# Reordering the start-up of a fused decoder layer: the first vectors are turned as one block, two copies change engine, one wait and eight warm-up matmuls leave

## The chip, the cores and the metric

The kernel runs on one core of one Trainium2 chip. The metric is device microseconds for one execution; the table below gives the median of three runs. The page and the rows come from one further profiled execution. Engines are named as the profile names them: PE is TensorE (matmuls and transposes), DVE is VectorE, ACT is ScalarE, POOL is GpSimd, SP is SyncE (which issues most DMAs).

## What is computed

One layer of a decoder on 512 tokens of width 1024. The part that the change touches is the beginning: the normalised input `h`, the combined projection `h @ w_in`, the RMS norms of the heads' queries and keys, and the compressed keys and values of the NSA heads.

```python
h = rms_norm(x, attn_norm[i])
(mq, mk, mv, nsq, kc, vc, ksl, vsl, kwn, vwn, ngate, mgate) = jnp.split(h @ w_in[i], cuts, axis=-1)
q_a = rms_norm(to_heads(mq, MOBA_HEADS), moba_q_gain[i])
k_a = rms_norm(to_heads(mk, MOBA_HEADS), moba_k_gain[i])
y_a = moba_attention(q_a, k_a, to_heads(mv, MOBA_HEADS), tab_moba)
# compressed keys and values of the NSA branch
blk = (t[:, :, idx] + pos).reshape(B, G, nc, NSA_CMP_LEN * dh)
return jax.nn.gelu(blk @ w1) @ w2
# rest of the layer
g_a, g_b = jnp.split(jax.nn.sigmoid(mgate), 2, axis=-1)
x = x + (g_a * (y_a @ w_br_moba[i]) + g_b * (y_b @ w_br_nsa[i])) @ w_o[i]
u = causal_dwconv(rms_norm(x, ffn_norm[i]) @ w_up[i], conv_w[i], conv_b[i])
x = x + (jax.nn.gelu(u_act) * u_lin) @ w_down[i]
x = x + jax.nn.sigmoid(x @ w_ple_gate[i]) * (p[i] @ w_ple[i])
```

## The kernel before

**Each engine has its own program, written out by hand**, and runs it strictly in order. The programs meet only at semaphores: `pool.wait_ge(w_hi, k)` holds the whole POOL queue until the semaphore `w_hi` has reached k. So the order of the statements in a block is the order of the work.

**Products in three matmuls.** Every float32 operand is split into a rounded high part and a low part (the rest). A product is `high*high + high*low + low*high`, three matmuls at lines 1511, 1512 and 1513. Splitting costs a copy (the high part) and a subtraction (the low part).

**Units of the projection.** The columns of `w_in` are taken in units of up to 384 columns, `w` = 0 to 7; `project(w, tt)` multiplies unit `w` with the 128 tokens of tile `tt` (0 to 3), over eight slices `kt` of the inner dimension. All units share one weight buffer (`raw`, `Wh`, `Wl`). For units 1 and 2, DVE makes the high part of every slice (L1172) and the low part of the even ones (L1179), POOL the low part of the odd ones (L670); `split_unit` holds these. PE waits slice by slice for the low parts (`w_lo`). A slice can be split once PE has used the slice of the unit before (`w_used`). Unit 0 (280 columns) is split by ACT (high, L836) and POOL (low, L732).

**Gates.** `gate(j)` multiplies gate columns with `h`; `gate_high` and `gate_low` split their weights (L1190, L1195 and POOL L674).

**The start, on PE**, in order: warm-up matmuls on a tile of ones (`warm`, L1696), transposes of the constants, more warm-up, 32 transposes of the normalised input (`turn_input`, L1528, four to a slice `kt`), `project_first` (unit 0, tiles in pairs), `gate(0)`, four `turn_vector(0, x)` (L1563, four transposes each, of the vectors `qn` to be compressed), `project(1, 0..2)`, `compress(0)` (L1599), `project(1, 3)`, `gate(1)`, `compress(1)`, `project(2, 0)`, `compress_out` (L1610), two `turn_vector(1, x)`, `project(2, 1)`, two more `turn_vector(1, x)`, `turn_compressed_keys` (L1617), `project(2, 2)`, and then the attention loop, whose later steps hold the other units, gates and turns.

**The input.** DVE scales the rows of x by their norm in eight instructions (L1205, semaphore `h_nat`), PE turns them, ACT writes the high part `hTh` from PSUM (L946), DVE the low part `hTl` (L1210, semaphore `hT_lo`). There are six PSUM banks for the eight turned slices: `turn_input(6)` and `turn_input(7)` wait for the first and the second `hT_lo`.

**The first heads' norm.** After unit 1, ACT squares its columns (L852), DVE sums them (L1235), takes the reciprocal root (lines 1148 to 1156) and multiplies (L1243, `norm_first`; the semaphore `norm_done` counts its two halves). The products go into `qn`, which lies over the buffer that `compress(1)` reads, so L1243 waits for `cmp_hidden` 2, the end of `compress(1)`. `turn_vector(1, x)` turns the result into PSUM bank 1 or 4 by turns; ACT writes the high part (`vec_high`, L875), DVE the low part (`vec_low`, L1269 and L1272, semaphore `vec_lo`), and the third and the fourth `turn_vector(1, x)` wait for `vec_lo` 1 and 2, since a bank has to be free.

**The compressed keys.** After `compress_out`, DVE normalises them in a chain of small instructions (L1344 to L1350, semaphore `kcn_done`), PE turns them, ACT and DVE split them.

## Time and profile before

| what | value |
| --- | --- |
| median of three runs | 929.18 us (928.06 to 931.38) |
| the profiled execution's own time | 928.06 us |
| its span in the profile | 926.0 us |
| PE busy | 888.6 us, 96% of the span |
| DVE, ACT, POOL busy | 426.5, 411.1, 434.7 us |
| the chain that ended last | PE 82%, DVE 7%, POOL 3%, ACT 3%, issue 3%, DMA 1% |

The span runs from the first to the last instruction of the profiled execution; the time adds 2.1 us around it. Times in the rows are microseconds from the start of the span. In a timeline, "x8" is a row that stands for eight instructions in a row, and the bracket says how long the engine had been idle before, and which instruction released it. A duration holds an instruction's waiting for its operands' ports, too, so that two rows of the same instruction can differ.

### The profile page before, as it was taken

How to read it: one execution, taken by the hardware profiler on the slowest of the kernel's cores; microseconds unless marked ns; L12 is line 12 of the kernel's file. 1: busy time of each engine (PE TensorE's matmuls, PEld its weight loads, DVE VectorE, ACT ScalarE, POOL GpSimd, SP SyncE). 2: the span in 40 equal slices, each digit the busy share in tenths (PEclk: the TensorE clock that was granted, in tenths of full speed). 3: DMA queues.
4: the chain of work that ended last, by engine and by line, in shares of the span. 5: the costliest groups of instructions: out<-in, count | busy, mean ns of one | idle time of the engine just before them, and what ended most of it. 6: DMA issues, size and time to landing. Idle time of an engine off the chain costs nothing.

```text
span 926.0 us, 13400 instructions
## 1 busy us (share of the span) xinstructions
PE 888.6 (96%) x4601; PEld 766.5 (83%) x4601; DVE 426.5 (46%) x961; ACT 411.1 (44%) x893; POOL 434.7 (47%) x557
## 2 busy tenths in 40 slices
PE   8999899998999799999999999999999999999998
PEld 8898798897899678787788788888888888888886
DVE  5445756866756545545412644444444440021124
ACT  5224554654746354644344454444444442232321
POOL 4841653554533433655363374444444445454350
PEclk9999999999999899999999999999999999999999
DMA  6835323333121034436543453333333333332213
GB/s 205 183 97 151 101 67 95 89 68 95 46 58 47 14 91 133 139 127 228 183 143 91 137 160 93 101 93 101 91 92 96 98 97 108 101 92 91 91 58 136
DMA packets 101365, 99.33 MB, mean 107 GB/s; under 512 B 15956, under 2 KB 76084, under 8 KB 101300
## 3 DMA queue, kind: packets, MB, share of 16 engines
q1 hardware_dynamic: 101247, 98.48, 36.4%
q8 instruction: 38, 0.62, 0.3%
q14 instruction: 27, 0.22, 0.1%
q10 hardware_dynamic: 53, 0.01, 0.0%
HBM read 87.58 MB, written 10.88 MB: 106 GB/s over the span
## 4 chain that ended last, share of the span: by engine, by line
PE 82%; DVE 7%; POOL 3%; ACT 3%; issue 3%; DMA 1%; SPq 0%; ACTq 0%; DVEq 0%; POOLq 0%
PE banks L1511 25%; PE banks L1513 24%; PE banks L1512 24%; PE banks L1662 2%; PE banks L1642 1%; PE banks L1641 1%; DVE plain_arena L1263 1%; PE banks L1571 1%; DVE split_arena L1282 1%; PE banks L1599 1%; ACT split_arena L1008 1%; DMA plain_arena<-gates 1%; DVE split_arena L1195 1%; DVE plain_arena L1296 1%; DMA plain_arena<-in_conv_w_dram 1%
## 5 line engine op out<-in xcount | busy, mean ns | idle before, releaser
L1511 PE MATMUL banks<-split_arena 128*128 128x512 f32 (+4 forms) x1228 | 464.5, 378 | 16.6 <-POOL split_arena L670 7.2
L1513 PE MATMUL banks<-split_arena 128*128 128x512 f32 (+4 forms) x1228 | 454.6, 370 | 0.0
L1512 PE MATMUL banks<-split_arena 128*128 128x512 f32 (+4 forms) x1228 | 454.3, 370 | 0.0
L694 POOL TENSOR_TENSOR split_arena<-plain_arena,split_arena 128x512 fp32r<-128x512 f32 x184 | 241.3, 1324 | 254.1 <-ACT split_arena L936 234.8
L1511 PEld LDWEIGHTS banks<-split_arena 128*128 128x128 f32 x1228 | 231.6, 189 | 56.1 <-POOL split_arena L670 8.6
L1513 PEld LDWEIGHTS banks<-split_arena 128*128 128x128 f32 x1228 | 231.6, 189 | 35.5
L1512 PEld LDWEIGHTS banks<-split_arena 128*128 128x128 f32 x1228 | 231.9, 189 | 32.0
L936 ACT ACTIVATE split_arena<-plain_arena 128x512 fp32r<-128x512 f32 x184 | 113.0, 628 | 192.5 <-PE banks L1513 178.8
L1469 DVE SCALAR_TENSOR_TENSOR plain_arena<-banks,plain_arena 128x511 f32<-128x511 f32 x44 | 32.7, 743 | 133.2 <-ACT plain_arena L1048 133.2
L895 ACT ACTIVATE plain_arena<-plain_arena 128x128 f32<-128x128 f32 (+1 forms) x96 | 54.0, 562 | 65.0 <-DVE plain_arena L1296 64.6
L709 POOL TENSOR_SCALAR plain_arena<-plain_arena 128x128 f32<-128x128 f32 (+1 forms) x64 | 40.7, 636 | 72.8 <-DVE plain_arena L1313 72.6
L1296 DVE CUSTOM_DVE_ANT_0 plain_arena<-banks,plain_arena 128x128 f32<-128x128 f32 (+1 forms) x96 | 46.7, 487 | 51.0 <-PE banks L1642 50.3
L920 ACT ACTIVATE split_arena<-banks 128x128 fp32r<-128x128 f32 (+1 forms) x96 | 41.4, 431 | 64.2 <-PE banks L1662 55.4
L1331 DVE TENSOR_TENSOR split_arena<-banks,split_arena 128x128 fp32r<-128x128 f32 (+1 forms) x96 | 46.2, 482 | 16.4 <-ACT split_arena L920 15.0
L1662 PE MATMUL banks<-plain_arena 128*128 128x128 f32 x240 | 43.3, 279 | 6.9 <-POOL plain_arena L709 4.7
L1487 DVE TENSOR_TENSOR plain_arena<-banks,plain_arena 128x512 f32<-128x512 f32 x8 | 5.0, 684 | 86.5 <-PE banks L1513 86.5
L674 POOL TENSOR_TENSOR split_arena<-plain_arena,split_arena 128x512 fp32r<-128x512 f32 x16 | 27.7, 1733 | 33.3 <-DVE split_arena L1190 21.2
L670 POOL TENSOR_TENSOR split_arena<-plain_arena,split_arena 128x384 fp32r<-128x384 f32 (+1 forms) x28 | 31.3, 1123 | 21.8 <-ACT split_arena L836 12.3
L1048 ACT ACTIVATE plain_arena<-banks,plain_arena 128x512 f32<-128x512 f32 x44 | 30.7, 778 | 22.0 <-PE banks L1513 22.0
L706 POOL TENSOR_SCALAR plain_arena<-plain_arena 128x128 f32<-128x128 f32 (+3 forms) x32 | 17.7, 552 | 46.4 <-DVE plain_arena L1313 46.4
L1662 PEld LDWEIGHTS banks<-plain_arena 128*128 128x128 f32 x240 | 28.6, 142 | 10.0 <-POOL plain_arena L709 7.0
L1471 DVE SCALAR_TENSOR_TENSOR plain_arena<-banks,plain_arena 128x510 f32<-128x510 f32 x44 | 32.9, 749 | 1.5
(170 smaller groups left out, 822.9 us busy)
## 6 DMA issues: line engine op xcount, KB each, us to landing
plain_arena<-in_w_up_dram SPq DMA_DIRECT2D x88, 256.0 KB, 3.1
plain_arena<-in_w_down_dram SPq DMA_DIRECT2D x44, 256.0 KB, 2.6
plain_arena<-in_w_in_dram SPq DMA_DIRECT2D x18, 512.0 KB, 4.5
plain_arena<-in_w_in_dram SPq DMA_DIRECT2D x32, 192.0 KB, 4.2
plain_arena<-in_x_dram SPq DMA_DIRECT2D x8, 512.0 KB, 5.4
gates<-plain_arena SPq DMA_DIRECT2D x16, 256.0 KB, 2.0
plain_arena<-skew SPq DMA_DIRECT2D x16, 256.0 KB, 4.1
plain_arena<-gates SPq DMA_DIRECT2D x16, 256.0 KB, 4.1
```

The source lines that it names most:

```text
L694: pool.tensor_tensor(W2l[:, c % RING, :], raw2[:, c % RING, :], W2h[:, c % RING, :].bitcast(F32), ALU.subtract).then_inc(w2_lo, 1)
L709: pool.tensor_scalar(p_, p_, r, gsig[:, s["i"], h:h + 1], ALU.mult, ALU.mult).then_inc(scaled, 1)
L895: nc.scalar.activation(prob[:, t % 4, 0:nk], prob[:, t % 4, 0:nk], ACT.Exp, bias=mneg[:, t % 4:t % 4 + 1], scale=-1.0, accum_out=rsum[:, t ...
L920: nc.scalar.activation(PTh[:, s["u"] % 2, 0:i + 1, P * i:P * (i + 1)], PS[:, 4 + t % 2, 0:P * (i + 1)].rearrange("p (j q) -> p j q", j=i + ...
L936: nc.scalar.activation(W2h[:, c % RING, :], raw2[:, c % RING, :], ACT.Copy).then_inc(w2_hi, 1)
L1296: nc.vector.tensor_tensor_reduce(out=prob[:, t % 4, 0:nk], in0=PS[:, 2 + t % 2, 0:nk], in1=strip[:, n % 2, e, S - nk:S], scale=1.0, scalar ...
L1331: nc.vector.tensor_tensor(PTl[:, s["u"] % 2, 0:i + 1, P * i:P * (i + 1)], PS[:, 4 + t % 2, 0:P * (i + 1)].rearrange("p (j q) -> p j q", j= ...
L1471: nc.vector.scalar_tensor_tensor(out=dst[:, f % 2, 2:S], in0=PS[:, b, 0:S - 2], scalar=cst[:, CONVW + col:CONVW + 1 + col], in1=dst[:, f % ...
L1511: nc.tensor.matmul(o, ah, bh, start=first, stop=False)
L1512: nc.tensor.matmul(o, ah, bl, start=False, stop=False)
L1513: return nc.tensor.matmul(o, al, bh, start=False, stop=last)
L1662: ins = nc.tensor.transpose(PS[:, 4 + t % 2, P * j:P * (j + 1)], prob[:, t % 4, P * j:P * (j + 1)], ident)
```

## The change

Seven edits, all before the attention loop:

1. POOL's low parts of unit 0 no longer wait for `h_nat` 8, the end of DVE's scaling of the input; they wait for their high parts alone.
2. The second warm-up has 8 matmuls in place of 16.
3. The two copies of tiles 2 and 3 of unit 0 into `qn`, which ACT made from PSUM (L951), are made by DVE from the copy in SBUF (`qkv`), between the two halves of `split_unit(1)`; `dup_act` becomes `dup_dve`.
4. On DVE, the two small instructions on `gsig` stand ahead of the four copies `tcmp` instead of behind them.
5. On PE, all four `turn_vector(1, x)` stand ahead of `project(2, 0)`; `compress_out` stays behind it, with its result in bank 4 in place of bank 7, and waits for `vec_lo` 4.
6. On DVE, `norm_first` and `vec_low` stand ahead of `split_unit(2)`, which is cut in two halves by the last two `vec_low`; `gate_high(2)` and `gate_low(2)` move ahead of the compressed keys. On ACT the four `vec_high` stand ahead of `take_proj(2, 0)`, and `take_proj(2, 1)` moves behind the compressed values.
7. On POOL, `v_low(1)` stands ahead of its half of `split_unit(2)`. Two waits for the compressed values move from `gate(2)` to the first turn of probabilities.

```diff
         def up_bank(u):
...
-        cmp_bank = {"hidden": 2, "out": 7, "turned": 5}
+        cmp_bank = {"hidden": 2, "out": 4, "turned": 5}
...
-            pool.wait_ge(h_nat, 2 * NT)
             for kt in range(KT):
                 pool.wait_ge(w_hi, kt + 1)
...
+            v_low(1)
             split_unit(2, range(KT))
-            v_low(1)
             split_gate(2)
...
             for tt in range(NT):
-                if tt >= 2:
-                    act.wait_ge(proj_filled, tt + 1)
-                    for a in range(2):
-                        ins = nc.scalar.activation(qn[:, tt, :, a * DH:(a + 1) * DH],
-                                                   PS[:, proj_bank(0, tt), 0:256].rearrange("p (v c) -> p v c", v=4), ACT.Copy)
-                    if tt == 3:
-                        ins.then_inc(dup_act, 1)
                 take_proj(0, tt)
...
-            for tt in range(2):
-                take_proj(2, tt)
-                vec_high(2 * tt)
-                vec_high(2 * tt + 1)
+            for x in range(4):
+                vec_high(x)
+            take_proj(2, 0)
             act.wait_ge(cmp_out, 1)
...
             ins.then_inc(vc_hi, 1)
+            take_proj(2, 1)
             act.wait_ge(cmp_turned, 1)
...
-            split_unit(1, range(KT))
-            for x in range(4):
-
-                dve.wait_ge(tcmp_a, x + 1)
-                nc.vector.tensor_copy(tcmp[DH:P, x, 0:S - 1], PS[DH:P, vec_bank(0, x), 1:S]).then_inc(tcmp_b, 1)
+            split_unit(1, range(4))
+            for tt in range(2, NT):
+                dve.wait_ge(qkv_done, tt + 1)
+                for a in range(2):
+                    ins = nc.vector.tensor_copy(qn[:, tt, :, a * DH:(a + 1) * DH], qkv[:, tt, 0:256].rearrange("p (v c) -> p v c", v=4))
+            ins.then_inc(dup_dve, 1)
+            split_unit(1, range(4, KT))
+
             dve.wait_ge(gsig_tanh, 1)
...
-            split_unit(2, range(KT))
             norm_first()
             vec_low(0)
             vec_low(1)
+            split_unit(2, range(4))
+            vec_low(2)
+            vec_low(3)
+            split_unit(2, range(4, KT))
+            gate_high(2)
+            gate_low(2)
 
             dve.wait_ge(cmp_out, 1)
...
-            vec_low(2)
-            vec_low(3)
-            gate_high(2)
-            gate_low(2)
             dve.wait_ge(vc_hi, 1)
...
-                pe.wait_ge(gate_tanh, 2)
+                pe.wait_ge(vec_lo, 4)
...
             warm(20)
             turn_consts()
-            warm(16)
+            warm(8)
...
             gate(1)
             compress(1)
+            for x in range(4):
+                turn_vector(1, x)
             project(2, 0)
             compress_out()
-            turn_vector(1, 0)
-            turn_vector(1, 1)
             project(2, 1)
-            turn_vector(1, 2)
-            turn_vector(1, 3)
             turn_compressed_keys()
             project(2, 2)
```

**POOL, at the start of the kernel**, from its last memsets to the split of the first gate. Names are tiles, `w_hi`, `h_nat` and `g_hi` semaphores; `x7` is seven instructions in a row. Before:

```order
L662 MEMSET split_arena 128x64 x2
L663 MEMSET plain_arena 16x512
L664 MEMSET plain_arena 16x128
L732 TENSOR_TENSOR split_arena<-plain_arena,split_arena 128x280 [waits w_hi,h_nat]
L732 TENSOR_TENSOR split_arena<-plain_arena,split_arena 128x280 [waits w_hi] x7
L674 TENSOR_TENSOR split_arena<-plain_arena,split_arena 128x512 [waits g_hi]
```

And now:

```order
L662 MEMSET split_arena 128x64 x2
L663 MEMSET plain_arena 16x512
L664 MEMSET plain_arena 16x128
L731 TENSOR_TENSOR split_arena<-plain_arena,split_arena 128x280 [waits w_hi] x8
L674 TENSOR_TENSOR split_arena<-plain_arena,split_arena 128x512 [waits g_hi]
```

Nothing moves, but the first of the eight subtractions has lost its wait for DVE.

**DVE, from the gate split ahead of unit 2 to the vectors' low parts.** Before, the twelve instructions of `split_unit(2)` (L1172 and L1179; the first three of them here) come ahead of the norm:

```order
L1190 CAST split_arena<-plain_arena 128x1024 [waits gate_filled,graw_in]
L1195 TENSOR_TENSOR split_arena<-plain_arena,split_arena 128x512 [waits g_hi]
L1172 CAST split_arena<-plain_arena 128x384 [waits w_used,raw_in0]
L1172 CAST split_arena<-plain_arena 128x384 [waits w_used,raw_in1]
L1179 TENSOR_TENSOR split_arena<-plain_arena,split_arena 128x384 [waits w_hi]
```

Now they stand behind the norm and the first two low parts (the row on L1242 is L1243 of before, L1268 and L1271 are L1269 and L1272, L1164 and L1171 are L1172 and L1179):

```order
L1242 TENSOR_TENSOR plain_arena<-plain_arena 128x8x64 [waits cmp_hidden,dve_chain]
L1242 TENSOR_TENSOR plain_arena<-plain_arena 128x8x64 x3
L1268 SCALAR_TENSOR_TENSOR split_arena<-banks,plain_arena,split_arena 64x512 [waits vec_hi]
L1271 SCALAR_TENSOR_TENSOR split_arena<-banks,plain_arena,split_arena 128x512 [waits vec_hi]
L1164 CAST split_arena<-plain_arena 128x384 [waits w_used,raw_in0]
L1164 CAST split_arena<-plain_arena 128x384 [waits w_used,raw_in1]
L1171 TENSOR_TENSOR split_arena<-plain_arena,split_arena 128x384 [waits w_hi]
L1164 CAST split_arena<-plain_arena 128x384 [waits w_used,raw_in2]
L1164 CAST split_arena<-plain_arena 128x384 [waits w_used,raw_in3]
L1171 TENSOR_TENSOR split_arena<-plain_arena,split_arena 128x384 [waits w_hi]
L1268 SCALAR_TENSOR_TENSOR split_arena<-banks,plain_arena,split_arena 64x512 [waits vec_hi]
```

The weights of unit 2 have moved behind a wait for `cmp_hidden`.

**PE, behind `compress(1)`.** Before, `project(2, 0)` follows at once:

```order
L1599 MATMUL banks<-plain_arena 128x62 [waits hT_lo,bp_done,w1k_in]
L1599 MATMUL banks<-plain_arena 128x62 x15
L1511 MATMUL banks<-split_arena 128x384 [waits hT_lo,w_lo_even,qkv_done]
L1512 MATMUL banks<-split_arena 128x384
L1513 MATMUL banks<-split_arena 128x384
```

Now four blocks of transposes stand between the two:

```order
L1597 MATMUL banks<-plain_arena 128x62 x15
L1563 MATMUL banks<-plain_arena 128x128 [waits norm_done,tcmp_b]
L1563 MATMUL banks<-plain_arena 128x128 x3
L1563 MATMUL banks<-plain_arena 128x128 [waits norm_done,tcmp_b]
L1563 MATMUL banks<-plain_arena 128x128 x3
L1563 MATMUL banks<-plain_arena 128x128 [waits norm_done,vec_lo]
L1563 MATMUL banks<-plain_arena 128x128 x3
L1563 MATMUL banks<-plain_arena 128x128 [waits norm_done,vec_lo]
L1563 MATMUL banks<-plain_arena 128x128 x3
L1511 MATMUL banks<-split_arena 128x384 [waits hT_lo,w_lo_even,qkv_done]
```

They wait for DVE's norm and for its first low parts.

## Rows read from the trace of the kernel before

**Rows 1.** The page's first part: busy time of each engine.

```profile
PE 888.6 (96%) x4601; PEld 766.5 (83%) x4601; DVE 426.5 (46%) x961; ACT 411.1 (44%) x893; POOL 434.7 (47%) x557
```

**Rows 2.** Timeline of PE, start: start, duration, line, tiles, count, idle before.

```profile
11.27 3.84 PE L1696 MATMUL banks<-plain_arena 128*128 128x128 f32 x32
14.94 3.67 PE L1528 MATMUL banks<-plain_arena 128*128 128x128 f32 x32
18.37 0.38 PE L1511 MATMUL banks<-split_arena 128*128 128x280 f32 x1
```

**Rows 3.** Timelines of DVE, POOL and ACT in the same stretch.

```profile
12.87 3.26 DVE L1205 TENSOR_SCALAR plain_arena<-plain_arena 128x512 f32<-128x512 f32 x8
16.49 1.41 DVE L1210 SCALAR_TENSOR_TENSOR split_arena<-banks,plain_arena,split_arena 128x512 fp32r<-128x512 f32 x2 [0.36 <-ACT split_arena L946]
16.21 6.03 POOL L732 TENSOR_TENSOR split_arena<-plain_arena,split_arena 128x280 fp32r<-128x280 f32 x8 [11.67 <-DVE plain_arena L1205]
11.77 1.42 ACT L836 ACTIVATE split_arena<-plain_arena 128x280 fp32r<-128x280 f32 x4 [1.32 <-DMA plain_arena<-in_w_in_dram]
15.64 4.74 ACT L946 ACTIVATE split_arena<-banks,plain_arena 128x512 fp32r<-128x512 f32 x8 [0.34 <-PE banks L1528]
```

**Rows 4.** Timelines of DVE and POOL from 518 us, both with work queued.

```profile
518.17 0.69 DVE L1460 TENSOR_TENSOR split_arena<-plain_arena,split_arena 128x512 fp32r<-128x512 f32 x1
518.89 1.88 DVE L1455 SCALAR_TENSOR_TENSOR plain_arena<-plain_arena 128x512 f32<-128x512 f32 x1
520.69 1.78 DVE L1460 TENSOR_TENSOR split_arena<-plain_arena,split_arena 128x512 fp32r<-128x512 f32 x1
518.93 4.68 POOL L694 TENSOR_TENSOR split_arena<-plain_arena,split_arena 128x512 fp32r<-128x512 f32 x3 [19.32 <-DVE split_arena L1460]
```

**Rows 5.** Timelines of DVE and POOL from 57 us: unit 2 is split.

```profile
57.93 1.17 DVE L1172 CAST split_arena<-plain_arena 128x384 fp32r<-128x384 f32 x1
57.62 1.26 POOL L670 TENSOR_TENSOR split_arena<-plain_arena,split_arena 128x384 fp32r<-128x384 f32 x1 [7.81 <-DVE split_arena L1172]
59.45 1.26 POOL L670 TENSOR_TENSOR split_arena<-plain_arena,split_arena 128x384 fp32r<-128x384 f32 x1 [0.56 <-DVE split_arena L1172]
```

**Rows 6.** Groups by form, 24 to 40 us: count, busy us, mean ns, idle.

```profile
L1172 DVE CAST split_arena<-plain_arena 128x384 fp32r<-128x384 f32 x8 | 2.9, 361 | 4.1 <-PE banks L1513 4.1
...
L670 POOL TENSOR_TENSOR split_arena<-plain_arena,split_arena 128x384 fp32r<-128x384 f32 x4 | 3.9, 994 | 0.0
```

**Rows 7.** Timelines of DVE and PE, 37 to 40 us: the first turned vectors.

```profile
37.97 1.30 DVE L1220 COPY plain_arena<-banks 64x511 f32<-64x511 f32 x2 [5.42 <-ACT plain_arena L960]
38.72 1.26 PE L1563 MATMUL banks<-plain_arena 128*128 128x128 f32 x8 [0.97 <-DVE plain_arena L1220]
```

**Rows 8.** Timeline of PE from 69 us: unit 2 and what stands between.

```profile
69.01 0.42 PE L1511 MATMUL banks<-split_arena 128*128 128x384 f32 x1
...
73.35 0.63 PE L1610 MATMUL banks<-plain_arena 128*31 128x64 f32 x8
73.92 1.09 PE L1563 MATMUL banks<-plain_arena 128*128 128x128 f32 x8
...
80.58 0.30 PE L1617 MATMUL banks<-plain_arena 31*128 31x31 f32 x2 [0.53 <-DVE plain_arena L1350]
```

**Rows 9.** Timelines of DVE and ACT, 69 to 77 us: the first heads' vectors.

```profile
69.30 1.29 DVE L1243 TENSOR_TENSOR plain_arena<-plain_arena 128x512 f32<-128x512 f32 x2 [1.34 <-PE banks L1599]
75.33 0.76 DVE L1269 SCALAR_TENSOR_TENSOR split_arena<-banks,plain_arena,split_arena 64x512 fp32r<-64x512 f32 x1 [3.54 <-ACT split_arena L875]
77.09 0.28 DVE L1346 TENSOR_TENSOR plain_arena<-plain_arena 31x128 f32<-31x128 f32 x1
74.61 1.27 ACT L875 ACTIVATE split_arena<-banks,plain_arena 128x512 fp32r<-128x512 f32 x2 [0.66 <-PE banks L1563]
```

**Rows 10.** Timeline of PE, 302 to 308 us: its longest wait.

```profile
307.46 0.90 PE L1662 MATMUL banks<-plain_arena 128*128 128x128 f32 x3 [4.67 <-POOL plain_arena L709]
```

**Rows 11.** A stretch: length; PE, PEld, DVE, ACT, POOL busy; PEclk; DMA.

```profile
307.50:310.50 3.00, 3.00 (x11) 2.60 (x12) 0.56 (x1) 0.98 (x3) 1.09 (x2) 0.50 0.00 0
```

More of the change, by code:

```diff
@@ L314, in layer @@
         w_used, gate_filled = sem("w_used"), sem("gate_filled")
-        dup_pool, dup_act = sem("dup_pool"), sem("dup_act")
+        dup_pool, dup_dve = sem("dup_pool"), sem("dup_dve")
         qkv_done = sem("qkv_done")
@@ L824, in take_proj @@
                     act.wait_ge(dup_pool, 1)
-                    act.wait_ge(dup_act, 1)
+                    act.wait_ge(dup_dve, 1)
                     act.wait_ge(gsig_tanh, 1)
@@ L1215, in _ @@
             gate_low(0)
-            split_unit(1, range(KT))
+            split_unit(1, range(4))
[5 more added lines that the diff above has]
+            split_unit(1, range(4, KT))
+            dve.wait_ge(gsig_tanh, 1)
+            link(nc.vector.tensor_scalar(gsig, gsig, 0.5, 0.5, ALU.mult, ALU.add))
+            nc.vector.memset(gsig[0:CMP_LEN - 1, 0, 0:HN], 0.0)
             for x in range(4):
@@ L1220, in _ @@
                 nc.vector.tensor_copy(tcmp[DH:P, x, 0:S - 1], PS[DH:P, vec_bank(0, x), 1:S]).then_inc(tcmp_b, 1)
-            dve.wait_ge(gsig_tanh, 1)
-            link(nc.vector.tensor_scalar(gsig, gsig, 0.5, 0.5, ALU.mult, ALU.add))
-            nc.vector.memset(gsig[0:CMP_LEN - 1, 0, 0:HN], 0.0)
             gate_high(1)
@@ L1558, in turn_vector @@
                     pe.wait_ge(dup_pool, 1)
-                    pe.wait_ge(dup_act, 1)
+                    pe.wait_ge(dup_dve, 1)
                 else:
@@ L1651, in turn_probs @@
                 if t == 0:
-                    pe.wait_ge(vec_lo, 4)
+                    pe.wait_ge(vc_lo, 1)
                 if t == 1:
```

2 lines of the change are left out of this document (removed).

## The prediction

> **What bounds the kernel now.** I read four views in this order. The page's busy times first: PE works in 96% of the span, DVE, ACT and POOL in less than half each [rows 1]. The first reading is therefore that a microsecond taken from the other engines is worth nothing unless PE waits for it, and one that makes PE wait is paid in full. The change touches the first 85 us only, so the second view is PE's timeline there, and the third the timelines of the engines that it waits for. PE has little idle time in this part: 0.97 us for DVE's copies at 38.72 [rows 7] and 0.53 us for the compressed keys at 80.58 [rows 8]. That is the most that a new order could win there, beside warm-up. The fourth view is of places where DVE and POOL both have work queued, since the change puts such pairs together.
>
> **The warm-up (edit 2).** Sixteen warm matmuls are 32 instructions and take PE from 11.27 to the first transpose at 14.94 [rows 2]. Eight fewer free (14.94 − 11.27) / 2 = 1.8 us. They are not on the path. `turn_input(7)` needs the second low part of the input, which DVE ends at 16.49 + 1.41 = 17.90 [rows 3]; its four transposes are the last of 32 that took 3.67 us, so they began near 18.0, and unit 0 followed at 18.37 [rows 2]. PE was already at the heels of DVE. What can be won is DVE's idle 0.36 us ahead of L1210, which hangs on ACT's 0.34 us wait for the first transposes [rows 3]: 0.3 us, if DVE is not late for another reason.
>
> **The lost wait (edit 1).** It is. POOL's eight subtractions on unit 0 started at 16.21, after an idle time of 11.67 us that DVE's L1205 ended [rows 3]. Without the wait the first starts with its high part, one of four that ACT makes from 11.77 in 1.42 us [rows 3]: at about 12.2. So POOL works through the whole of L1205, which begins at 12.87. What the two do to each other when both have a queue is in the trace [rows 4]: DVE instructions that take 0.69 us alone take 1.88 and 1.78, and start 1.80 apart, while POOL gets through three in 4.68. They alternate, one of each, and each waits for the other's to end. A copy of the fast kind, SBUF to SBUF, does the same [rows 5, 6]: 1.17 us beside a POOL subtraction that ends at 58.88, 0.36 us on average elsewhere. L1205 reads and writes SBUF and covers 512 elements in 3.26 / 8 = 0.41 us [rows 3], the pace of that copy.
>
> The Trainium skill states this as a rule (SBUF — State Buffer, section "Who interferes with whom"): DVE and GpSimd share a pair of SBUF ports, and the one that starts first holds it for its whole instruction; it counts `tensor_scalar` among the instructions that take the pair. By it L1205 is blocked, which no row of this trace shows for this instruction; without the rule one might hope that only casts and two-input instructions suffer, and the term below would be zero.
>
> The price: one turn of each takes 1.80 us [rows 4] where the two alone would need 0.69 and 1.24 to 1.29; so a turn costs about the sum less 0.15. For a POOL subtraction of 280 columns (6.03 / 8 = 0.75) and an L1205 (0.41) that is 1.0 us. Eight turns from 12.2 end at 20.2, and L1210 starts there in place of 16.49: **+3.7 us**. Everything behind hangs on it: `turn_input(7)` by two low parts, unit 0 by that. POOL comes out 2 us earlier and wins nothing with it, as its next work, the gate, waits for DVE. Bounds: −0.3 if the two do not touch, +4.4 if each turn costs the plain sum, 1.16, and no turn overlaps.
>
> **The two copies (edits 3 and 4).** ACT's four copies were no one's bound, because PE went on with `gate(0)` without a wait; their going is worth nothing. DVE's four are at most 4 × 0.36 [rows 6] = 1.4 us. DVE was idle for 5.42 us ahead of the `tcmp` copies [rows 7]. Into that gap go these 1.4, and half of `split_unit(1)`, four casts and two subtractions (4 × 0.36 + 2 × 0.55 = 2.5), for which I take 0.55, a bit over half of POOL's row. That leaves 1.5 us for blocking by POOL, whose L670 takes 0.99 each [rows 6] in the same stretch. I take 0; if two more turns are lost, PE's wait of 0.97 us [rows 7] grows by up to 0.5.
>
> **The vectors ahead of unit 2 (edits 5 to 7).** This is the largest term. Times here are those of before, to which the 3.7 is added at the end. PE ends `compress(1)` shortly ahead of 69.3: before, unit 2 starts at 69.01 with its weights long split, and DVE's L1243, which had waited 1.34 us for `compress(1)`, starts at 69.30 and makes a half in 1.29 [rows 9], behind PE's back. Now PE waits for it.
> - `turn_vector(1, 0)` starts at 70.6, ACT's high part 0.69 later (74.61 against 73.92 [rows 8, 9]) at 71.3, and ends at 71.95; DVE, free of its second half at 71.8, makes low parts 1 and 2 (0.76 each) until 73.5. The last `turn_vector` ends near 74.1.
> - Only then does DVE begin to split unit 2. Before, that happened from 57 to 64 us, beside PE's unit 1. Now the splits are queued behind L1243's wait for `cmp_hidden`, and DVE stands still in its place. A pair of slices took 59.45 − 57.62 = 1.83 us, DVE and POOL blocking each other [rows 5]. Four pairs are 7.3, less what of the first DVE alone needs, and the two low parts in the middle add 2 × 0.7 = 1.4. From 73.5: the first slice is ready at 74.6, the last (POOL's) at 73.5 + 7.3 + 1.4 − 0.6 = 81.6.
> - `project(2, 0)` took 73.35 − 69.01 = 4.3 us [rows 8]; now it follows the slices and ends at 81.6 + 0.6 = 82.2. `compress_out` takes 0.57 (73.92 − 73.35 [rows 8]), `project(2, 1)` 4.3: 87.1. The keys are ready when DVE has done the gate's split (0.7 twice, and a POOL subtraction in its way) and the chain that took 80.58 − 77.09 = 3.5 [rows 8, 9]: 83.8 + 3.5 = 87.3. So L1617 starts at 87.3 and not at 80.58: **+6.7 us**. From there `project(2, 2)` and the loop follow as before.
> Bounds: without any blocking a pair costs DVE 0.36 × 2 + 0.55 = 1.3, and the term is 6.7 − 4 × 0.5 = 4.7; with the keys' chain blocked by the gate's subtraction for longer, 8. Nothing gives it back: from the keys on, PE, DVE and ACT have the same work as before, and the loop's first steps wait for unit 2's last tile and what is made of it. The two moved waits for the compressed values and bank 4 are reached later than their signals.
>
> **The sum.** 3.7 + 0 + 6.7 = 10.4 us on the profiled execution's 928.06 gives 938.5. The median of the runs is 1.1 above that execution, well inside the range.
>
> **The rivals.** *The clock falls.* After an idle time of 4.67 us [rows 10], PE's granted clock is 0.50, 1.2 GHz, for the 3 us from 307.5 [rows 11]; half of these are lost, some 1.5 to 1.7 us each time. The new waits are each shorter, but PE has only 32 transposes to do from 13.1 to 22, and is less than half busy from 69 to 82. For it: transposes are thin work. Against it: the short gaps elsewhere did not do it. One or two falls: 940 to 942. The Trainium skill (TensorE: Matmul & The Clock Gate, section "Part 4: PE-mode transpose") says that transposes do not count as work for the gate; by it the first stretch would fall, where the 32 transposes of before, right behind warm matmuls, cannot tell.
>
> *POOL does not slow L1205*, either since the lock stays with DVE from one L1205 to the next or since this instruction needs one port only. Then the first term is −0.3: 928.06 − 0.3 + 6.7 = 934.5. The alternation [rows 4] speaks against the first, the pace of L1205 against the second.
>
> *The second term is small*, since the slices come faster than I think: 4.7 in place of 6.7, and without the first term: 928.06 − 0.3 + 4.7 = 932.5.
>
> *Faster.* With the first vectors done ahead of unit 2, all queues stand further ahead of PE when the loop begins, and the loop's waits shrink. The dearest is the one of 4.67 us for POOL's L709, with the fall of the clock behind it [rows 10, 11]: 4.7 + 1.6 = 6.3. It needs POOL and DVE to be early, so they must not block each other: L1205 gives −0.3, and unit 2 starts at 74.6 and runs through, with L1617 at 74.6 + 4.3 + 0.6 + 4.3 = 83.8 and a second term of +3.2. Sum −3.4: 924.7. The point from which it decides is a pair of slices in about 1.1 us, PE's pace. A pair takes 1.83 [rows 5], and the wait at 302.8 lies 200 us behind the change, with POOL's own queue as its cause, so I give it little.
>
> **How the numbers follow.** My forecast (both terms, clock as before, 936.5 to 940): 0.60. One or two falls of the clock on top (940 to 943): 0.15. No blocking of L1205 (934 to 936): 0.14. Both small (931.5 to 934): 0.06. Faster: 0.02, and about the same, by something that no row shows: 0.03. The range leaves out the last two, most of the one before them and the top of the second: 933.5 to 942.5. A change of 0.3% (2.8 us) is about what a measurement of this kernel can tell. Faster 0.02, same 0.04, slower 0.94.
>
> **What will show it.** Right: the eight L1205 take about 8 us in place of 3.26, with POOL's subtractions between them; unit 0's first matmul stands near 22; PE idles about 1.3 us ahead of `turn_vector(1, 0)`; the slices of `project(2, 0)` have gaps that DVE's low parts and POOL's L670 end; the keys' transposes (L1617 of before) stand near 91. Wrong: L1205 still in 3.3 us; unit 2 without gaps; or a loop that is shorter than before by more than a microsecond.

## The result, and the profile after

The changed kernel takes **943.78 us** (median of 5 runs, 942.12 to 945.08). The kernel before, run beside it, takes 928.52 (5 runs, 928.06 to 931.38). The ratio is 1.0152, with an interval of [1.0132, 1.0174] (it is not the quotient of the two medians, which is 1.0164). The profiled execution took 943.29 us with a span of 941.3, 15.2 us more than before. The forecast was 938.5 and its range ended at 942.5, so the sign was right and the size was not.

Busy times first, from the page of the changed kernel:

```profile
PE 894.5 (95%) x4585; PEld 769.2 (82%) x4585; DVE 438.2 (47%) x965; ACT 410.6 (44%) x889; POOL 434.4 (46%) x557
```

Against [rows 1] PE has 16 instructions fewer and is busy 5.9 us longer. PE has no new work, so part of the loss is matmuls that ran slower. The rest is waiting.

**The start.** Timelines of the changed kernel, DVE, then POOL, then PE (start, duration, engine, line, operation, tiles, count; in brackets the idle time before and what released it):

```profile
12.09 0.16 DVE L1140 TENSOR_TENSOR plain_arena<-plain_arena 128x4 f32<-128x4 f32 x1
12.28 0.69 DVE L1141 SCALAR_TENSOR_TENSOR plain_arena<-plain_arena 128x4 f32<-128x4 f32 x1
13.01 0.70 DVE L1142 SCALAR_TENSOR_TENSOR plain_arena<-plain_arena 128x4 f32<-128x4 f32 x1
...
15.95 4.77 DVE L1197 TENSOR_SCALAR plain_arena<-plain_arena 128x512 f32<-128x512 f32 x8
20.64 5.65 DVE L1202 SCALAR_TENSOR_TENSOR split_arena<-banks,plain_arena,split_arena 128x512 fp32r<-128x512 f32 x8
```

```profile
12.18 6.28 POOL L731 TENSOR_TENSOR split_arena<-plain_arena,split_arena 128x280 fp32r<-128x280 f32 x8 [7.63 <-ACT split_arena L835]
```

```profile
17.06 0.45 PE L1528 MATMUL banks<-plain_arena 128*128 128x128 f32 x1 [3.07 <-DVE plain_arena L1197]
...
23.65 0.37 PE L1511 MATMUL banks<-split_arena 128*128 128x280 f32 x1
```

POOL starts at 12.18, as worked out. But DVE is then still in the square root of the norm, and its tiny instructions of 128 x 4 elements go from 0.16 to 0.70 us each, five of them, in step with POOL's. That is 5 x 0.54 = 2.7 us ahead of the scaling. The scaling itself (L1197) takes 4.77 us in place of 3.26 [rows 3]; POOL has some three of its eight subtractions left when it begins. DVE's low parts (L1202) start at 20.64 in place of 16.49: +4.15. Not all of this is POOL's: the root's first instruction starts at 10.88, before at 10.48, ahead of any of POOL's subtractions. Counted from there, DVE needs 9.76 us to its first low part in place of 6.01, so the blocking costs 3.75. Unit 0 starts at 23.65 in place of 18.37: +5.28. The further 1.1 us are on PE, which needs 3.01 us from DVE's first low part to unit 0 in place of 1.88: its granted clock is 0.50 in this stretch (below).

**The first turned vectors.** Timelines of DVE, POOL and PE:

```profile
34.45 0.47 DVE L1164 CAST split_arena<-plain_arena 128x384 fp32r<-128x384 f32 x1 [0.27 <-DMA plain_arena<-in_w_in_dram]
34.84 2.40 DVE L1171 TENSOR_TENSOR split_arena<-plain_arena,split_arena 128x384 fp32r<-128x384 f32 x1
37.16 3.78 DVE L1212 COPY plain_arena<-plain_arena 128x256 f32<-128x256 f32 x4
...
43.67 0.99 DVE L1217 TENSOR_SCALAR plain_arena<-plain_arena 128x96 f32<-128x96 f32 x1
```

```profile
29.12 7.72 POOL L737 TENSOR_SCALAR plain_arena<-plain_arena 16x1 f32<-16x1 f32 x32
36.80 1.78 POOL L743 COPY plain_arena<-plain_arena 128x256 f32<-128x256 f32 x4
38.56 2.02 POOL L670 TENSOR_TENSOR split_arena<-plain_arena,split_arena 128x384 fp32r<-128x384 f32 x2
```

```profile
41.47 1.03 PE L1563 MATMUL banks<-plain_arena 128*128 128x128 f32 x8
45.55 1.73 PE L1563 MATMUL banks<-plain_arena 128*128 128x128 f32 x8 [3.05 <-DVE plain_arena L1222]
```

DVE's four copies take 3.78 us in place of the 1.4 that I set, one subtraction 2.40 in place of 0.55, and the small `gsig` instruction 0.99 in place of 0.21. PE waits 3.05 us where it waited 0.97 [rows 7].

**Unit 2.** Timelines of PE, DVE and POOL:

```profile
79.03 1.07 PE L1563 MATMUL banks<-plain_arena 128*128 128x128 f32 x8 [1.55 <-DVE plain_arena L1242]
81.24 1.97 PE L1563 MATMUL banks<-plain_arena 128*128 128x128 f32 x8 [1.13 <-DVE split_arena L1268]
83.07 0.66 PE L1511 MATMUL banks<-split_arena 128*128 128x384 f32 x1
...
87.41 0.45 PE L1511 MATMUL banks<-split_arena 128*128 128x384 f32 x1 [0.30 <-DVE split_arena L1171]
...
90.82 0.63 PE L1608 MATMUL banks<-plain_arena 128*31 128x64 f32 x8
...
95.82 0.31 PE L1615 MATMUL banks<-plain_arena 31*128 31x31 f32 x2
```

```profile
82.89 1.43 DVE L1164 CAST split_arena<-plain_arena 128x384 fp32r<-128x384 f32 x2
...
88.63 0.55 DVE L1171 TENSOR_TENSOR split_arena<-plain_arena,split_arena 128x384 fp32r<-128x384 f32 x1
```

```profile
88.79 1.25 POOL L670 TENSOR_TENSOR split_arena<-plain_arena,split_arena 128x384 fp32r<-128x384 f32 x1 [0.56 <-DVE split_arena L1164]
```

This is the forecast's picture: a wait for the norm, then slices at DVE's pace, then the keys. The last slice, POOL's, is done at 90.04; the forecast's 81.6, moved by this run's +8.29 at this place, is 89.9.

**The clock.** Stretches of the changed kernel (length; busy time and instructions of PE, PEld, DVE, ACT, POOL; PEclk; DMA):

```profile
16.00:20.00 4.00, 2.13 (x7) 1.36 (x8) 4.00 (x7) 0.24 (x1) 2.46 (x3) 0.50 0.00 0
37.00:41.00 4.00, 4.00 (x19) 3.30 (x18) 4.00 (x6) 0.00 (x0) 3.58 (x6) 1.00 0.67 84
46.00:49.00 3.00, 3.00 (x13) 2.87 (x13) 1.82 (x4) 1.66 (x3) 0.00 (x0) 0.50 0.00 0
...
80.50:86.50 6.00, 5.26 (x19) 4.93 (x20) 5.90 (x11) 1.84 (x3) 2.50 (x2) 0.50 0.50 142
```

PE runs at 1.2 GHz in three stretches before the loop where it ran at 2.4 before. The first begins at 11.7, in the warm-up and ahead of POOL's first subtraction, so edit 1 does not start it; four traces of the experiments below without edit 1 have a fall there too, which ends by 15.7. In the changed kernel it lasts until 21.9, over the transposes, which now come with gaps. The one from 46 us follows the wait of 3.05. It adds 0.4 us to the turned vectors (45.55 to 46.93, before 38.72 to 39.74) and slows the matmuls of `project(1)`: from its start to `compress(0)` 13.66 us, before 12.56. The third, over unit 2, hides behind DVE, which is busy for 5.90 of these 6.00 us and without a gap until the slices are made.

**Where the 15.2 us arise**, by the start of PE's steps in the two traces:

| step | before | after | later by | new here |
| --- | --- | --- | --- | --- |
| unit 0 | 18.37 | 23.65 | 5.28 | +5.28 |
| first pair of turned vectors | 36.71 | 41.47 | 4.76 | -0.52 |
| `project(1, 0)` | 39.74 | 46.93 | 7.19 | +2.43 |
| `compress(0)` | 52.30 | 60.59 | 8.29 | +1.10 |
| `compress(1)` | 65.52 | 73.81 | 8.29 | 0 |
| keys' transposes | 80.58 | 95.82 | 15.24 | +6.95 |
| end of the span | 926.0 | 941.3 | 15.3 | +0.1 |

The forecast had 3.7 in the first two rows, 0 in the next two, 6.7 in the keys' row, and 0 in the last.

### The profile page after: what moved, and what is told of

Read it like the earlier page. It is cut to its first block, busy times and chain, and to the rows that moved or that the text cites. A ratio compares the mean times of both kernels' runs of the same rounds, so it can differ in the third digit from the quotient of the medians.

```text
span 941.3 us, 13367 instructions
## 1 busy us (share of the span) xinstructions
PE 894.5 (95%) x4585; PEld 769.2 (82%) x4585; DVE 438.2 (47%) x965; ACT 410.6 (44%) x889; POOL 434.4 (46%) x557
## 3 DMA queue, kind: packets, MB, share of 16 engines
HBM read 87.58 MB, written 10.88 MB: 105 GB/s over the span
## 4 chain that ended last, share of the span: by engine, by line
PE 79%; DVE 9%; POOL 3%; issue 3%; ACT 3%; DMA 2%; SPq 1%; DVEq 0%; ACTq 0%; POOLq 0%
PE banks L1511 24%; PE banks L1512 23%; PE banks L1513 23%; PE banks L1660 2%; PE banks L1640 1%; PE banks L1639 1%; DVE plain_arena L1262 1%; PE banks L1571 1%; DVE split_arena L1281 1%; DMA plain_arena<-in_x_dram 1%; PE banks L1597 1%; DMA plain_arena<-in_w_in_dram 1%; POOL split_arena L670 1%; ACT split_arena L1000 1%; DVE split_arena L1187 1%
## 5 line engine op out<-in xcount | busy, mean ns | idle before, releaser
L670 POOL TENSOR_TENSOR split_arena<-plain_arena,split_arena 128x384 fp32r<-128x384 f32 (+1 forms) x28 | 31.9, 1141 | 26.9 <-DVE split_arena L1164 14.6
```

The lines of the kernel that those rows point to most:

```text
L670: pool.tensor_tensor(Wl[:, kt, 0:c], raw[:, kt, 0:c], Wh[:, kt, 0:c].bitcast(F32), ALU.subtract).then_inc(w_lo[1], 1)
```

## Experiments

Medians and ratios are against the kernel before on the same chip. "Keys" is the start of the keys' transposes in the run's trace, "rest" the span from there to the end (before: 80.58 and 845.4; after: 95.82 and 845.5), "mean clock" the mean granted clock of that traced execution. The kernel before itself came out between 928.52 and 930.74 from one group of runs to the next, so across groups the ratios compare better than the medians. Each diff stands for the edits that it names.

### One edit taken back from the changed kernel

The first takes back edit 1:

```diff
+            pool.wait_ge(h_nat, 2 * NT)
             for kt in range(KT):
```

> The changed kernel with edit 1 undone: POOL again waits for the end of DVE's scaling of the input before it subtracts on unit 0. Theory 1 (the two engines block each other, which cost the start 5.3 us in all, of which some 1.1 through PE's clock): the eight scalings take 3.3 us again, unit 0 starts near 18.3 in place of 23.65, the time falls by 5 to 6.5 us to about 938. Rival (too little warm-up, so that a slow PE clock in the transposes makes the loss): unit 0 still starts beyond 21, the time falls by less than 2.5 us.

The second takes back edits 3 and 4:

```diff
-            split_unit(1, range(4))
-            for tt in range(2, NT):
...
+            split_unit(1, range(KT))
```

> The changed kernel with edits 3 and 4 undone: ACT makes the two copies of unit 0 into qn again, and DVE's small instructions on gsig stand behind its tcmp copies. Theory 1 (DVE, held up by POOL's copies and subtractions, comes 2.1 us late to the tcmp copies, and the longer wait of 3.05 us lets PE's clock fall for 3.4 us, which costs 1.1 more): PE's wait ahead of the third turned vector is near 1 us again, the time falls by 2 to 3.3 us. Rival (that wait comes from the late start of unit 0 and would be there with ACT's copies too): the time stays within 0.7 us.

The third takes back edits 5 to 7:

```diff
-            for x in range(4):
-                turn_vector(1, x)
             project(2, 0)
```

> The changed kernel with edits 5 to 7 undone: project(2, 0) directly behind compress(1), and the split of unit 2 ahead of the norm on DVE. Theory 1 (DVE splits unit 2 too late for PE, 6.9 us): the time falls by 6.5 to 7.5 us, and project(2, 0) has no gap. Rival (the loop's first steps gain from the early vectors and give part back): it falls by less than 5 us, and the stretch from the keys' transposes to the tenth step is longer than in the changed kernel.

The fourth takes back edit 2:

```diff
-            warm(8)
+            warm(16)
```

> The changed kernel with 16 warm-up matmuls again in place of 8. Theory 1 (PE has spare time there; the first transposes wait for the blocked DVE): the warm-up ends near 15, unit 0 starts at 22.5 to 23.7, the time falls by 0 to 1.3 us (the more, if the clock does not fall in the transposes). Rival (the short warm-up lets the clock fall and that is most of the loss at the start): the time falls by 3 us or more.

| after, without | median | ratio | keys | rest | mean clock |
| --- | --- | --- | --- | --- | --- |
| edit 1 | 942.81 | 1.0123 [1.0091, 1.0155] | 92.28 | 849.5 | 0.981 |
| edits 3, 4 | 939.94 | 1.0107 [1.0077, 1.0138] | 91.56 | 845.1 | 0.990 |
| edits 5 to 7 | 936.14 | 1.0061 [1.0038, 1.0084] | 87.63 | 848.8 | 0.987 |
| edit 2 | 943.22 | 1.0143 [1.0115, 1.0171] | 94.51 | 845.1 | 0.989 |

Edits 5 to 7 are the dearest, as expected (7.6 us by the medians, 8.5 by the ratios). Two misses: edits 3 and 4 are worth 3.8 us (4.2 by the ratios), and edit 1 only 1.0 (2.7 by the ratios, whose intervals overlap). Its trace explains this. Unit 0 is back at 18.38, but PE now waits longer for the vectors, and the keys come only 3.5 us earlier. DVE and PE without edit 1:

```profile
30.99 4.83 DVE L1213 COPY plain_arena<-plain_arena 128x256 f32<-128x256 f32 x4 [1.47 <-ACT plain_arena L831]
```

```profile
41.23 1.97 PE L1564 MATMUL banks<-plain_arena 128*128 128x128 f32 x8 [4.00 <-DVE plain_arena L1223]
```

Behind the keys 4.0 us are lost again: PE's clock falls at 118 us (for 6.8) and at 227 (3.4), where neither the trace of before nor that of the changed kernel has a fall. The time of one kernel's executions follows the clock: 943.92 and 943.50 at a mean of 0.981, 942.12 at 0.985, 938.44 at 0.990.

### One edit alone on the kernel before

The same four parts, each put into the kernel before: edit 1; edits 3 and 4; edits 5 to 7; edit 2.

> The kernel before with edit 1 alone: POOL no longer waits for the end of DVE's scaling of the input. Theory 1 (POOL's subtractions hold up DVE's root and scaling): unit 0 starts 3.7 to 5 us later than 18.37, and the time rises by 3.7 to 6 us. Rival (the loss needs the short warm-up too): unit 0 starts less than 2 us later.

> The kernel before with edits 3 and 4 alone: DVE makes two copies of unit 0 into qn between the halves of its split of unit 1. Theory 1 (DVE's copies, casts and subtractions are held up by POOL and end after the turned vectors are there): PE waits 3 to 4 us ahead of the third turned vector in place of 0.97, the time rises by 2 to 3 us, more by up to 4 where the clock falls after the wait. Rival (this was an effect of the shifted start): the wait stays under 1.5 us and the time within 0.7 us.

> The kernel before with edits 5 to 7 alone. Theory 1: from compress(1) to the keys' transposes 22.0 us in place of 15.07, the time rises by 6.9 us, more by 1 to 3 if the clock falls in the half-idle stretch and after. Rival (DVE's late start is made up in the loop): it rises by less than 5 us.

> The kernel before with edit 2 alone: 8 warm-up matmuls in place of 16 behind the constants. Theory 1 (PE is bound there by DVE's low parts of the input): unit 0 starts 0 to 0.3 us earlier and the time stays within 1 us. Rival (PE's clock falls in the transposes for lack of work ahead of them): unit 0 starts 1 to 3 us later.

| before, with | median | ratio | keys later by | rest |
| --- | --- | --- | --- | --- |
| edit 1 | 932.24 | 1.0047 [1.0025, 1.0069] | 4.2 | 845.5 |
| edits 3, 4 | 932.95 | 1.0045 [1.0030, 1.0060] | 5.2 | 845.5 |
| edits 5 to 7 | 938.13 | 1.0100 [1.0085, 1.0115] | 6.0 | 848.7 |
| edit 2 | 929.88 | 1.0006 [0.9990, 1.0022] | 0.5 | 846.3 |

The delays of the keys add up: 4.2 + 5.2 + 6.0 + 0.5 = 15.9, against 15.24 with all edits at once. (The 5.2 hold 1.5 of a fall in the warm-up, ahead of unit 0, which edits 3 and 4 do not touch; they themselves cost 3.7 there. So one trace places the keys to about a microsecond: in the trace of the later low parts below, where nothing ahead of 200 us is changed, they come 0.95 later than before.) The times do not, since they hold falls of the clock behind the keys that come and go. Two of them make the third row's rest 3.3 us longer. Such a fall needs nothing of the change. These are stretches around a wait of PE for POOL's L670, first in the kernel before (1.75 us, until 107.31), then in the one with edits 5 to 7 alone (1.74 us, until 113.29):

```profile
102.00:106.00 4.00, 2.32 (x11) 1.25 (x9) 2.21 (x2) 3.29 (x7) 4.00 (x6) 1.00 0.35 91
106.00:109.00 3.00, 1.69 (x10) 1.69 (x11) 2.97 (x7) 0.82 (x3) 1.63 (x2) 1.00 0.39 87
109.00:113.00 4.00, 3.92 (x26) 3.56 (x25) 2.74 (x8) 2.35 (x7) 0.48 (x1) 1.00 0.77 225
```

```profile
108.00:112.00 4.00, 2.32 (x11) 1.25 (x9) 2.21 (x2) 3.28 (x7) 4.00 (x6) 1.00 0.36 93
112.00:115.00 3.00, 1.71 (x5) 1.72 (x6) 2.97 (x7) 0.84 (x3) 1.60 (x2) 0.54 0.41 92
115.00:119.00 4.00, 4.00 (x16) 3.81 (x16) 0.66 (x2) 0.56 (x2) 0.00 (x0) 0.50 0.74 221
```

The work ahead of the wait is the same to the instruction (first rows), and so is the wait. One keeps 2.4 GHz and the other drops to 1.2: 16 matmuls in 4 us in place of 26. All 18 traces have this wait, with 1.74 or 1.75 us, and seven of them have a fall at it. One of the seven is the trace of the later low parts (clock 0.57 for the 3 us from 106.91), whose program up to there is that of the kernel before.

### What makes edits 5 to 7 and edit 1 dear

The changed kernel, but DVE splits unit 2 ahead of the norm; PE's new order stays:

```diff
+            split_unit(2, range(KT))
             norm_first()
             vec_low(0)
             vec_low(1)
-            split_unit(2, range(4))
             vec_low(2)
             vec_low(3)
-            split_unit(2, range(4, KT))
```

> The changed kernel, but DVE splits unit 2 ahead of the norm again, as before; PE's new order stays. Theory 1 (two costs of about the same size: PE waits for the turned vectors, and then for the slices of unit 2): project(2, 0) runs without gaps, from compress(1) to the keys' transposes 18.5 us (22.0 in the changed kernel, 15.07 before), the time falls by 3.3 us against the changed kernel. Rival (the late split is the whole loss): 15 to 16 us, the time falls by 6 us or more.

The keys come at 92.79, 19.9 us behind `compress(1)` (72.85), against 22.0 in the changed kernel and 15.1 before; 941.48 us, 1.0134 [1.0110, 1.0157]. I expected 18.5. Of the 6.95 us of edits 5 to 7, 4.9 stay with the weights split in time. PE still waits 1.55 and 0.72 us for norm and low parts, and its clock falls at 78.4 for 6.8 us:

```profile
78.07 1.62 PE L1562 MATMUL banks<-plain_arena 128*128 128x128 f32 x8 [1.55 <-DVE plain_arena L1242]
80.41 1.97 PE L1562 MATMUL banks<-plain_arena 128*128 128x128 f32 x8 [0.72 <-DVE split_arena L1268]
```

The fall is the larger part of the 4.9. `project(2, 0)` has no gaps here and takes 5.83 us (82.03 to 87.86) in place of 4.34 [rows 8], and the turned vectors take about 1.3 us longer: 2.8. The two waits are 2.3, less the 0.53 for the keys that is gone. With the weights split late, as in the changed kernel, such a fall hides behind DVE. So the late split is worth 2.1 us as long as the clock falls; without the fall it would be about 5 (6.95 - 2.3 + 0.5), an estimate that no run tests.

The kernel before with edit 1, its scaling cut into 511 columns and 1:

```diff
-                    nc.vector.tensor_scalar(part, part, st[:, 80 + tt:81 + tt], None, ALU.mult).then_inc(h_nat, 1)
+                    nc.vector.tensor_scalar(part[:, 0:511], part[:, 0:511], st[:, 80 + tt:81 + tt], None, ALU.mult)
+                    nc.vector.tensor_scalar(part[:, 511:512], part[:, 511:512], st[:, 80 + tt:81 + tt], None, ALU.mult).then_inc(h_nat, 1)
```

> The kernel before with edit 1, and each of DVE's eight scalings cut into 511 columns and one column. Theory 1 (the scaling of 512 columns takes DVE's second SBUF port, which POOL's subtractions hold; one of 511 runs on one port): each pair takes 0.7 to 0.8 us in all, slower alone than 0.41 but without being held up; the subtractions of POOL take 0.77 as alone; DVE's root, whose instructions read two operands, is held up as in f1. Unit 0 starts near 22, within 1 us of f1. Rival (POOL holds up every DVE instruction on SBUF): each takes 1 us and more, and unit 0 starts 2 us later than in f1.

```profile
15.19 0.87 DVE L1204 TENSOR_SCALAR plain_arena<-plain_arena 128x511 f32<-128x511 f32 x1
15.98 0.20 DVE L1205 TENSOR_SCALAR plain_arena<-plain_arena 128x1 f32<-128x1 f32 x1
...
19.25 0.20 DVE L1205 TENSOR_SCALAR plain_arena<-plain_arena 128x1 f32<-128x1 f32 x1
19.37 0.47 DVE L1204 TENSOR_SCALAR plain_arena<-plain_arena 128x511 f32<-128x511 f32 x1
```

A width of 511 is blocked like one of 512 (0.87 beside POOL, 0.47 behind it), so an odd width does not escape. 933.31 us, 1.0061 [1.0039, 1.0084], the same as edit 1 alone within the intervals. This trace keeps 2.4 GHz in the start, the only one of the eight with edit 1 that does: from 14.50 to 21.75 PE has nothing but the input's transposes to do, and its clock stays at 1.00. Unit 0 stands at 21.75 in place of 23.06 with edit 1 alone. Of these 1.3 us DVE has 0.8, as its low parts start at 19.89 in place of 20.67; the clock has 0.5.

### What makes edits 3 and 4 dear

The first of three variants of the kernel before with edits 3 and 4 makes the copies from PSUM:

```diff
-                    ins = nc.vector.tensor_copy(qn[:, tt, :, a * DH:(a + 1) * DH], qkv[:, tt, 0:256].rearrange("p (v c) -> p v c", v=4))
+                    ins = nc.vector.tensor_copy(qn[:, tt, :, a * DH:(a + 1) * DH], PS[:, proj_bank(0, tt), 0:256].rearrange("p (v c) -> p v c", v=4))
```

> The kernel before with edits 3 and 4 alone, but DVE's two copies read PSUM in place of SBUF, behind the same waits. Theory 1 (a DVE instruction is held up by POOL only if it reads SBUF on two ports or reads two SBUF operands): the four copies take 0.3 to 0.45 us each in place of 1.1 to 2.2, the casts and subtractions behind them are held up as before, PE's wait ahead of the third turned vector shrinks from 3.4 us to under 1.5. Rival (any DVE instruction that writes SBUF is held up): the copies take over 1 us as with SBUF.

```profile
30.83 1.42 DVE L1213 COPY plain_arena<-banks 128x256 f32<-128x256 f32 x4 [2.34 <-ACT plain_arena L831]
32.16 1.63 DVE L1165 CAST split_arena<-plain_arena 128x384 fp32r<-128x384 f32 x2
33.72 2.70 DVE L1172 TENSOR_TENSOR split_arena<-plain_arena,split_arena 128x384 fp32r<-128x384 f32 x1
```

The copies are no longer blocked (four in 1.42 us), but the wait stays, 2.92 us: the subtraction behind them now takes 2.70. 933.26 us, 1.0045 [1.0027, 1.0064].

The second puts the copies behind the whole split:

```diff
-            split_unit(1, range(4))
+            split_unit(1, range(KT))
             for tt in range(2, NT):
...
-            split_unit(1, range(4, KT))
```

> The kernel before with edits 3 and 4 alone, and the four copies behind the whole of split_unit(1) instead of between its halves. In the run with edits 3 and 4 as they are, DVE had split its first half by 30.3, then stood until 32.46 for tile 2 of unit 0, and the second half came out at 40.7 us, behind the copies and blocked by POOL's L670. Theory (the copies' wait holds the second half back until POOL's own subtractions have begun): the second half runs in the idle 2.2 us ahead of 32.5, the copies take about 5 us blocked and end near 37.7, gsig 1.0, the tcmp copies begin near 38.8, and PE's wait ahead of the second pair of turn_vector is 1 to 2 us in place of 3.4; time 929.5 to 931.5. Rival (the copies alone, wherever they stand, cost the term): the wait stays above 3 us and the time at 933.

```profile
32.88 6.98 DVE L1213 COPY plain_arena<-plain_arena 128x256 f32<-128x256 f32 x4
39.78 0.20 DVE L1217 TENSOR_SCALAR plain_arena<-plain_arena 128x96 f32<-128x96 f32 x1
```

```profile
34.21 1.42 POOL L744 COPY plain_arena<-plain_arena 128x256 f32<-128x256 f32 x4
35.60 3.90 POOL L670 TENSOR_TENSOR split_arena<-plain_arena,split_arena 128x384 fp32r<-128x384 f32 x4
```

The instructions of DVE's copy line in this run (duration in ns, smallest, median, largest):

```profile
L1213 DVE COPY plain_arena<-plain_arena x4: 281/951/5032, 32.9 to 39.6; 128x256 f32<-128x256 f32 x4
```

The theory missed. The split does get through ahead of POOL's subtractions, but then one copy that takes 0.28 us alone takes 5.03 (33.62 to 38.65). POOL's four copies and the first three of its subtractions pass it. PE waits 3.60 us ahead of the first pair, which needs the copies, and 0.55 ahead of the second. 934.73 us, 1.0034 [1.0018, 1.0051]. The rival holds in size, with the wait in another place.

The third takes edit 4 back, so that `gsig` stands behind `tcmp` as before:

```diff
-            dve.wait_ge(gsig_tanh, 1)
-            link(nc.vector.tensor_scalar(gsig, gsig, 0.5, 0.5, ALU.mult, ALU.add))
...
+            dve.wait_ge(gsig_tanh, 1)
```

> The kernel before with edit 3 alone: the copies stand between the two halves on DVE, the two small instructions on gsig stay behind the tcmp copies (edit 4 taken back). In the run with both, gsig's instruction took 0.99 us in place of 0.21, blocked by POOL, right ahead of the tcmp copies. Theory (edit 4 is a full microsecond of the wait): the wait ahead of the second pair is 2.4 in place of 3.4 us and the time 0.5 to 1.5 below 932.95. Rival (edit 4 is worth nothing, since the tcmp copies are blocked in its place): 3.2 to 3.6 us and no difference.

PE waits 3.09 us against 3.39 with both edits; 934.27 us, 1.0036 [1.0017, 1.0055]. So edit 4 is worth 0.3 us of the wait, and nothing that the time shows. The ratios of all four forms of edit 3 (1.0034 to 1.0045) cannot be told apart. What they share is the amount: DVE's four copies, and what they push back, fall into a stretch of 11 to 13 us in which POOL's queue has no wait (its small instructions, its own four copies, its first subtractions). In the run with edits 3 and 4 alone DVE needs 9.2 us (32.46 to 41.66) for copies, second half of the split and `gsig`, which is 4.1 us of work by the forecast's prices.

### A version that beats both

POOL's low parts of the values of units 5 and 7 two steps later in its loop, put into the kernel before. It aims at PE's longest wait [rows 10]; POOL made those low parts ahead of the work that PE waited for.

```diff
-                if t in VALUES and VALUES[t] != 6:
+                if t in VALUES and VALUES[t] < 5:
                     v_low(VALUES[t])
...
+                if t - 2 in VALUES and VALUES[t - 2] in (5, 7):
+                    v_low(VALUES[t - 2])
```

> The kernel before; only POOL's low parts of the values of units 5 and 7 (four instructions) stand two steps later in the loop. This takes 2.8 us of POOL's work out of PE's wait of 4.67 us near 303 us. If the falls of PE's clock at 307 and 317 us hang on that wait, they go too: the time falls by 2.8 + 1.7 to 3.4, 4.5 to 6 us. If the falls stay: by 2.8 us. If POOL is needed for something else at once: within 1 us.

PE's waits of this run there:

```profile
306.83 0.55 PE L1664 MATMUL banks<-plain_arena 128*128 128x128 f32 x3 [1.25 <-POOL plain_arena L709]
...
319.12 0.50 PE L1513 MATMUL banks<-split_arena 128*128 128x512 f32 x1 [1.43 <-DVE split_arena L1197]
```

The wait shrinks from 4.67 to 1.25, one of 1.43 appears behind it, and the two falls of the clock at 307 and 317 are gone (this trace has others, at 11.8 and 107.3, in front of the changed place): the rest is 842.5 us in place of 845.4. **924.22 us, 0.9953 [0.9935, 0.9971].** The same on top of the changed kernel, and with edit 2 (8 warm matmuls) on the kernel before:

> The changed kernel with POOL's low parts of the values of units 5 and 7 two steps later, which took 5.4 us (929.64 to 924.22) from the kernel before. Additive: 943.8 - 5.4, about 938.4, and a ratio near 1.0095. If what it won there was partly two falls of the clock (at 308 and 318) that the changed kernel's run meets as well, the same; if the falls come elsewhere whatever is done, as the change's own do, 2.8 us only: 941.

> The kernel before with edit 2 (8 warm matmuls in place of 16) and the later low parts of units 5 and 7. Edit 2 alone gave 1.0006 [0.999, 1.0022], the later low parts alone 0.9953 [0.9935, 0.9971]. If both stand by themselves: 924 to 925, a ratio of 0.995 to 0.996. If the shorter warm-up moves the clock's falls, up to 926.5.

On the changed kernel 938.87 us, 1.0090 [1.0069, 1.0111]: additive as expected, with a rest of 842.0. With edit 2 on the kernel before 924.68 us, 0.9936 [0.9916, 0.9956]: no more than without it can be claimed.

## Why the prediction was wrong, and where it was right

Two steps failed: the copies' term, taken at 0, measured 3 to 4 us, and the clock did not stay as before. The two large terms, 3.7 and 6.7, came out as forecast. None of the rivals had a larger price for the copies; the dearest reached 943, and the measured 943.78 lies above it.

- **Warm-up (edit 2), taken at 0.** Right: 1.0006 alone.
- **Lost wait (edit 1), +3.7.** The mechanism is right, and so is the size on DVE: in the seven traces with edit 1 and whole scalings, it needs 9.67 to 9.76 us from the root's first instruction to its first low part in place of 6.01, so 3.7 more. The place was partly wrong: I had L1205 take 8 us and it took 4.77, while the root's five small instructions, which I did not look at, lost 2.7; in the other six traces two to four of them are blocked and the scaling takes 5.29 to 6.35. That the sum agrees to a tenth is partly luck. The time alone (932.24 - 928.56 = 3.7) says less, as its interval is 2.3 to 6.4 us. In the changed kernel's trace unit 0 came 5.28 later: 3.75 by the blocking, 0.4 by DVE's later start, 1.1 by PE's clock. The Trainium skill (SBUF — State Buffer, section "Who interferes with whom") counts two-input instructions with both operands in SBUF among those that meet GpSimd's reads; the 128 x 4 rows of 0.70 us agree.
- **Copies (edits 3 and 4), taken at 0, with up to 0.5 allowed.** This is the first step that failed. The changed kernel's trace shows 2.4 us up to `project(1, 0)` and 1.1 for the slow clock behind it; the four variants of the copies alone cost 3.2 to 4.2 by their ratios. I filled DVE's idle 5.42 us with 1.4 + 2.5 us of work and left 1.5 for "two more turns" of blocking, on the premise that a DVE instruction loses one POOL instruction per turn [rows 4]. Here it lost several: a subtraction took 2.40 beside a string of POOL's L737 (0.24 to 1.21 us each) and 2.70 beside its L670, and a copy took 5.03.
- **Vectors ahead of unit 2, +6.7.** Right: 6.95, with its parts where they were expected. All seven traces with edits 5 to 7 have a fall of the clock in this place, and none of the other eleven, so no run shows the term without it. In the changed kernel's trace DVE works without a gap there, so the fall adds little; with the weights split in time it costs 2.8.
- **"Clock as before".** The other failed step. The falls were a rival with 0.15 (one or two falls); there were three ahead of the loop, and about 2.6 us of the result are theirs (1.1 in the start, 0.4 in the turned vectors, 1.1 in `project(1)`). It was wrong to hold the short gaps of one trace against them: the same gap keeps the clock in one execution and loses it in the next.
- **The loop gives nothing back.** Right in the changed kernel's trace (+0.1).
- The sum misses 15.2 - 10.4 = 4.8 us: 3.5 by the copies and the clock behind them, 0.2 by unit 2, and 1.1 by the start (0.4 of DVE's later start and 1.1 of the clock, less 0.5 that is made up ahead of the first pair).

What stays open: what decides whether the clock falls in such a stretch. The runs show that it varies between executions of the same work, not why. What edits 5 to 7 would cost at full clock is open too.

## What to carry to other kernels

Idle time on DVE is only room for work if POOL is idle there too; look at both timelines before a copy moves from ACT to DVE, and price an SBUF instruction of DVE beside a POOL queue without waits by a bound that reaches nearly to the end of that queue, not at one turn. A wait that looks superfluous (POOL for DVE's scaling) may be what keeps the two apart. When single edits are timed, compare the delay of one fixed step in the traces beside the total: here the delays added up to within 0.7 us, the totals only to within 4.

## What the runs showed of the hardware

- A DVE copy of 0.28 us (SBUF to SBUF) took 5.03 us while seven POOL instructions passed it; a subtraction of 0.55 took 2.40 and 2.70. In [rows 4] the two engines take turns, so taking turns is not assured. The Trainium skill (SBUF — State Buffer, section "Who interferes with whom") says that whoever issues first has the shared ports for its whole instruction; the trace agrees for one instruction (a scaling of 511 columns takes 0.87 us beside POOL's subtractions and 0.47 behind them), and shows besides that the engine that waits need not be the next.
- DVE copies from PSUM in the same place were not held up (four in 1.42 us, where the SBUF form took 3.78 to 6.98).
- PE's granted clock fell to 0.50 in one execution and stayed at 1.00 in another after the same work and the same wait of 1.75 us; of 18 traces with this wait, seven have a fall at it.
- Over 32 transposes spread from 14.50 to 21.75 us, with nothing else on PE, the clock stayed at 1.00 in one trace; in the seven others with edit 1 it was at 0.50 for part of them.
